# Two decoder blocks on one core: the running sum of the down products is kept by ScalarE copies and accumulating DMAs in place of VectorE adds

**Profile.** How to read it: one execution, slowest core, us unless ns; L and a number is a source line. 1 busy time by engine, 2 the same in 40 slices (tenths; PEclk the granted TensorE clock), 3 DMA queues, 4 the chain that set the end, 5 groups by cost and what they waited for, 6 DMA issues and landing times.

```text
span 2619.8 us, 32127 instructions
## 1 busy us (share of the span) xinstructions
PE 2549.2 (97%) x12009; PEld 2112.1 (81%) x12009; DVE 2035.3 (78%) x2101; ACT 1292.6 (49%) x1456; POOL 0.2 (0%) x4
## 2 busy tenths in 40 slices
PE   5999999899999999999999999999999999999998
PEld 4788778788888888878988888887888888888886
DVE  6868788888889888887446666565688888888886
ACT  5344564454445445445445445444655555455554
POOL 0000000000000000000000000000000000000000
PEclk8999999999999999999999999999999999999999
DMA  9979879977776656654854444555455665566664
GB/s 344 365 275 324 328 272 344 239 277 256 257 257 217 198 192 196 202 195 137 251 165 145 146 146 155 177 199 171 161 177 193 200 200 192 193 198 201 193 194 143
DMA packets 268686, 568.24 MB, mean 217 GB/s; under 512 B 10401, under 2 KB 47135, under 8 KB 259248
## 3 DMA queue, kind: packets, MB, share of 16 engines
q1 hardware_dynamic: 266530, 563.83, 63.8%
q10 hardware_dynamic: 2064, 3.15, 1.1%
HBM read 561.69 MB, written 5.24 MB: 216 GB/s over the span
## 4 chain that ended last, share of the span: by engine, by line
PE 86%; DVE 4%; ACT 2%; issue 1%; DMA 0%; DVEq 0%; ACTq 0%
PE bank L1504 16%; PE bank L1506 15%; PE bank L1505 15%; PE bank L1912 11%; PE bank L1914 10%; PE bank L1913 10%; DVE wl L2323 1%; ACT wh L728 1%; PE bank L1459 1%; PE bank L2143 1%; PE bank L1880 1%; PE bank L2091 1%; PE bank L2126 0%; DVE X L2509 0%; DVE ACC L2344 0%
## 5 line engine op out<-in xcount | busy, mean ns | idle before, releaser
L2323 DVE TENSOR_TENSOR wl<-raw,wh 128x2048 fp32r<-128x2048 f32 (+4 forms) x506 | 982.6, 1948 | 387.2 <-ACT wh L728 374.2
L728 ACT ACTIVATE wh<-raw 128x2048 fp32r<-128x2048 f32 (+4 forms) x362 | 678.8, 1875 | 947.6 <-PE bank L1506 667.0
L1504 PE MATMUL bank<-wh,XTh 128*128 128x512 f32 (+4 forms) x1368 | 531.3, 388 | 9.1 <-DVE wl L2323 8.1
L1506 PE MATMUL bank<-wh,XTl 128*128 128x512 f32 (+4 forms) x1368 | 521.0, 381 | 0.0
L1505 PE MATMUL bank<-wl,XTh 128*128 128x512 f32 (+4 forms) x1368 | 519.8, 380 | 0.0
L1912 PE MATMUL bank<-wh,XTh 128*128 128x512 f32 x920 | 363.5, 395 | 0.2
L1914 PE MATMUL bank<-wh,XTl 128*128 128x512 f32 x920 | 358.6, 390 | 0.0
L1913 PE MATMUL bank<-wl,XTh 128*128 128x512 f32 x920 | 358.2, 389 | 0.0
L1504 PEld LDWEIGHTS bank<-wh,XTh 128*128 128x128 f32 x1368 | 258.9, 189 | 59.1 <-DVE wl L2323 10.8
L1506 PEld LDWEIGHTS bank<-wh,XTl 128*128 128x128 f32 x1368 | 258.3, 189 | 43.6
L1505 PEld LDWEIGHTS bank<-wl,XTh 128*128 128x128 f32 x1368 | 259.1, 189 | 40.7 <-issue 0.5
(11 more groups left out here) (366 smaller groups left out, 2906.0 us busy)
## 6 DMA issues: line engine op xcount, KB each, us to landing
raw<-in_w_ada SPq DMA_DIRECT2D x64, 1024.0 KB, 5.4
raw<-in_w_in SPq DMA_DIRECT2D x48, 1024.0 KB, 5.1
raw<-in_w_ffn_gate SPq DMA_DIRECT2D x44, 1024.0 KB, 5.1
raw<-in_w_ffn_up SPq DMA_DIRECT2D x44, 1024.0 KB, 5.1
raw<-in_w_ffn_down SPq DMA_DIRECT2D x44, 1024.0 KB, 4.9
raw<-in_w_gate SPq DMA_DIRECT2D x44, 1024.0 KB, 5.0
raw<-in_w_up SPq DMA_DIRECT2D x44, 1024.0 KB, 5.1
raw<-in_w_down SPq DMA_DIRECT2D x44, 1024.0 KB, 5.0
```

The source lines that it names most:

```text
L728: act.activation(wh[:, st.lin % 2, 0:width], raw[:, st.raw % 4, 0:width], ACT.Copy).then_inc(hi_made, 1)
L1504: pe.matmul(out_, hi_t[:, k, rows], w[0][:, q, :], start=first and q == 0, stop=False)
L1506: mm = pe.matmul(out_, lo_t[:, k, rows], w[0][:, q, :], start=False, stop=last and q == n - 1)
L2323: return dve.tensor_tensor(out_, a, b, op)
```

**Old kernel.**

| | before |
|---|---|
| time, median of 3 runs | 2619.03 us (2618.97 to 2619.39) |
| time of the profiled execution | 2621.62 us |
| its span | 2619.8 us |
| mean granted clock of TensorE | 0.987 |
| TensorE busy | 2549.2 us (97%) |
| VectorE busy | 2035.3 us (78%) |
| ScalarE busy | 1292.6 us (49%) |
| GpSimd busy | 0.2 us |
| DMA, mean over the span | 217 GB/s |

**Computes.**

```python
D_MODEL, SEQ = 2048, 256
D_FF = D_FF_2 = 5632

def first_block(x, ...):
    ...
    h = rms_norm(x, g_pre_ffn[l]) * (1.0 + scale_f) + shift_f
    f = (jax.nn.silu(h @ w_ffn_gate[l]) * (h @ w_ffn_up[l])) @ w_ffn_down[l]
    x = x + gate_f * rms_norm(f, g_post_ffn[l])

def second_block(x, ...):
    ...
    h = rms_norm_2(x, ln_ffn_pre[l])
    y = (jax.nn.silu(h @ w_gate[l]) * (h @ w_up[l])) @ w_down[l]
    x = x + rms_norm_2(y, ln_ffn_post[l])
```

**Patch.** In the looped passes VectorE's `add` calls are gone. ScalarE copies the two banks of each down product into a staging tile `YT` (two buffers of 128 x 2 x 512 float32) right behind the cast of a slab, and signals `y_added`. GpSimd waits for that and begins a DMA that adds the 512 KB of `YT` to `ROWB` in place; it waits for each to land before it begins the next, and ScalarE waits for the one before the last before it fills a buffer of `YT` again. The first cast of a pass is moved to the end of the pass before it, in the same order. `YT` takes the place in memory where the gain row `G` and others lie, so the load of the gain comes behind the last of these DMAs. The last two pieces of each feed-forward are added by VectorE as before.

```diff
+Y_SENT = 4 * (FN - 2)
+        sink = sb("sink", [P, RB])
+        YT = at("YT", [P, 2, RB, 512], misc)
...
                 if extra:
                     bias_row(5)
-                    sp.wait_ge(S("weighed"), 4 * RB)
-                    load("post_in", G[:, :], A["g_post_ffn"].partition_broadcast(P))
...
                 parts_by_group(FN - 1, 2)
+                if extra:
+                    sp.wait_ge(S("y_landed"), 16 * Y_SENT + 32)
+                    load("post_in", G[:, :], A["g_post_ffn"].partition_broadcast(P))
                 part_down(FN - 2)
...
+            sp.wait_ge(S("y_landed"), 2 * 16 * Y_SENT + 32)
             load("gain_in", G[:, :], A["ln_ffn_post_2"].partition_broadcast(P))
... (ScalarE)
-                    hi()
                     if n.groups == 2:
                         group_hi(n, i, 0)
                         hi()
...
+                def y_taken(n, i):
+
+                    act.wait_ge(slab_used, st.lins(-2))
+                    act.wait_ge(S("y_landed"), i * 64 + (16 * (Y_SENT * k + n + 1)))
+                    for r in range(RB):
+                        act.activation(YT[:, n % 2, r, :], PB[((6, 7), (0, 1), (6, 7), (2, 3))[n][r]][:, :], ACT.Copy)\
+                            .then_inc(S("y_added"), 1)
+
                 chunk(0)
                 hi()
+                hi()
...
                         seven(sevens, i)
-                        for m in range(5):
+                        for m in range(6):
                             if m == 2:
                                 skip(per == 16)
                             hi()
+                            if m >= 2:
+                                y_taken(m - 2, i)
... (VectorE)
-                        add(0, i, st.lins(-1))
                         lo()
-                        add(1, i, st.lins(-1))
                         lo()
                         weight_sums(sevens, i + 1, 0, (0,), 1)
-                        add(2, i, st.lins(-1))
                         lo()
                         weight_sums(sevens, i + 1, 0, (1,))
-                        add(3, i, st.lins(-1))
                         weight_sums(sevens, i + 1, 0, (3,))
...
                 lo()
+                dve.wait_ge(S("y_landed"), 16 * Y_SENT * (k + 1) + 32)
                 add(0, FN - 2, st.lins(-1))
... (GpSimd)
+        @block.gpsimd
+        def _(pool):
+            for m in range(2):
+                pool.dma_start(sink[:, m:m + 1], A["const"][:, m:m + 1], allow_slow_non_contiguous=True).then_inc(S("y_landed"), 16)
+                pool.wait_ge(S("y_landed"), 16 * (m + 1))
+            for k in range(2):
+                for m in range(Y_SENT):
+                    i, n = m // 4, m % 4
+                    sent = Y_SENT * k + m
+                    pool.wait_ge(S("y_added"), 8 * (FN + 1) * k + 8 + 8 * i + 2 * n + RB)
+                    pool.dma_start(ROWB[:, :, 512 * n:512 * n + 512], YT[:, n % 2, :, :], accum_op=ALU.add).then_inc(S("y_landed"), 16)
+                    pool.wait_ge(S("y_landed"), 16 * (sent + 1) + 32)
```

More of the change, by code:

```diff
@@ L1192, in seven @@
                         hi()
+                def y_taken(n, i):
[4 more added lines that the diff above has]
+                            .then_inc(S("y_added"), 1)
                 chunk(0)
                 hi()
+                hi()
                 y_all = 8 * (FN + 1) * (k + 1)
+                act.wait_ge(S("weighed"), 4 * RB if k == 0 else 4 * RB * (POST.index("xo") + 1))
                 for sevens, first, last, per in SEVENS[k]:
```

**After the run.** Run time stayed within half a per cent, up by 0.28%.

| | before | after |
|---|---|---|
| time, median | 2619.48 us (2618.0 to 2623.18, 9 runs) | 2627.86 us (2625.3 to 2631.1, 9 runs) |
| ratio | | 1.0028, 95% interval 1.0019 to 1.0037 |
| time of the profiled execution | 2621.62 us | 2627.86 us |
| its span | 2619.8 us | 2625.8 us |
| first loop stretch | 604.7 us | 607.5 us |

The kernel became 0.28% slower. A loop stretch here is the time from the start of the first matmul of `wh` with `HTh` (the turned hidden piece of a looped pass or of the piece behind the loop) to the start of the last, as the listing of that tile gives it: 589.9 to 1194.6 and 1986.0 to 2584.5 us before, 588.7 to 1196.2 and 1988.2 to 2592.1 us after. The two stretches together grew by 8.2 us, about the 8.4 us of the medians; the rest of the profiled span was 2.2 us shorter than before.

A forecast was written before the change was run, and what follows sets the result against it. TensorE was taken to bound both feed-forward loops, so the removed adds, ScalarE's copies and the later bank hand-back were all hidden, leaving under 1 us of handling around the loops. Forecast: no change, 2620.0 us, range 2616 to 2650.

The forecast's parts named there:

- likeliest case: Whole kernel: no change, 2620.0 us, within 0.2% of the time before, chance 0.60.
- TensorE bounds both loops: Both feed-forward loops: TensorE busy 304.00 of 304.00 and 200.00 of 200.00 us, so only unloading VectorE cannot shorten them.
- ScalarE's copies fit into its gap: Each down slab: two copies of about 0.58 us behind the cast, leaving some 2.3 of 3.52 us idle.
- The banks are handed back later, but in time: Down slabs: banks returned about 3.1 us after use instead of 1.3; next writer comes 5.44 us or more later.
- An accumulating transfer of 512 KB lands in 5 to 8 us: Four times per looped pass, one at a time: landing estimated from a 1 MB load's 5.0 us.
- ScalarE waiting for its staging buffer: Fourth copy of a pass: waits only if two transfers exceed 16.3 us, with some 2 us of slack behind.
- A landing time of 5.0 us for a 1 MB weight slab: Weight loads: page value of 5.0 us, used to estimate the accumulating transfer at 5 to 8 us.
- the DMA shares of 0.71 and 0.61: DMA engines in the two loop stretches: share already in use, named in the open term of the accumulating transfer.
- "Within 0.2%" at 0.60: Whole kernel: time stays within 0.2% of before, chance 0.60, against faster 0.05 and slower 0.35.
- the range of 2616 to 2650 us: Whole kernel: range given around the expected 2620.0 us.
- The extreme of 2670 us: Both loops: accumulate lands in 11 us or so, ScalarE waits 5.7 us, about 3 reach TensorE in each of 18 iterations.

**Why the prediction was right in its bounds and wrong in its likeliest case.**

The main cause: the accumulating DMAs ran beside weight slabs that are fetched just in time. Two slabs of `w_up` or `w_ffn_up` in each pass (up slabs) are asked for only when a buffer comes free, one in the middle of the down slabs and one at their end. They had landed 5.1 us after their issue; beside the transfers the earlier one took 6.8 to 8.6 us in every pass, which VectorE could absorb but for a few tenths of a us, and the later one 7.7 to 9.2 us in 4 of 18. That was too late for VectorE and so for TensorE, which stood still for 6.1 us in these four; behind the longest of them, 2.33 us, it also ran at the lower clock for a while, about 1.5 us more. The loops lost 8.2 us in all.

What shows it is the change with its 72 transfers cut to 16 of 512 columns and all else left in place: it took 2620.95 us, beside 2619.65 before, the loops took 1203.1 us (1203.2 before), and TensorE's standstills were gone. So the bytes of the transfers are needed for the loss, and the copies, the later hand-back of the banks and the issues on GpSimd cost nothing by themselves. With VectorE's adds put back and the same bytes sent from one half of the staging tile to the other, the kernel took 2629.26 us. That agrees, with less weight: these transfers had 10432 packets in place of 19648, and all that its loops lost fell in the first, while the change lost 2.8 us in the first and 5.4 in the second.

- TensorE bounds both loops, so unloading VectorE gains nothing: right. VectorE lost 88.5 us of work and the gap behind its splits grew from 0.58 to 3.15 us of waiting, while TensorE had been busy all the time already.
- ScalarE's copies fit into its gap: right. A pair took 1.06 us (1.17 was said), 2.55 us of the gap remained, and the kernel with the short transfers shows no cost of them.
- The banks are handed back later, but in time: right; no wait of TensorE for a copy appears.
- An accumulating transfer of 512 KB lands in 5 to 8 us: right in size. It took 4.8 to 9.5 us, 6.4 in the median. The Trainium skill, "DMA: Bandwidth & Descriptors", section "Anatomy of one DMA", gives about 2.0 us plus the bytes at 436 GB/s for one issued by GpSimd, an estimate of 3.2 us here. The trace differs, and the measurement decides: two such transfers that ran with no load beside them, in a kernel that held them back to the end of a loop, took 4.81 and 4.82 us.
- Its price was looked for in the wrong place, and that is the step that failed: the one way in which the transfers could cost time was taken to be ScalarE waiting for its staging buffer. That wait was 2.5 us in sum, and it is harmless: with the third and fourth transfers held back in every pass it came to 24.1 us over both loops, and the second loop took 599.9 us, 1.4 more than before. The other direction was left out. A landing time of 5.0 us for a 1 MB weight slab was read from the page and kept as it was, though 37.75 MB were to go over the same engines; the DMA shares of 0.71 and 0.61 were named, but only as what might slow the transfer. In the 18 us of a pass in which the transfers bunch, the share was 1.02 after the change and 0.54 before. The Trainium skill, same page, section "Queues, rings and completion order", has each DMA engine take turns between the queues that have work for it, packet by packet; the trace agrees in so far as a load and a transfer that overlapped both slowed down, the load from 5.1 to 7.5 us and the transfer from 4.8 to 6.9.
- "Within 0.2%" at 0.60 and 2620.0 us was therefore wrong: 2627.86 us is 0.28% above the time before. That it lies in the range of 2616 to 2650 us is in part luck: the range was left open for slow transfers that stop ScalarE, and the time came in by another way. The extreme of 2670 us, from a stall of 3 us in each of 18 passes, didn't come.
- The clock wasn't in the sum at all. Behind the standstill of 2.33 us matmuls ran 0.43 us apart instead of 0.23, which added about 1.5 us; behind the other three (0.92, 1.10 and 1.71 us) the granted clock stayed at 1.00. The Trainium skill, "TensorE: Matmul & The Clock Gate", section "Back-to-back issue gap", puts the gap of a single matmul of 512 columns at 512 / 1.2 GHz, or 427 ns, at the lower level and about 216 ns at the higher; the trace agrees at the lower and has 227 ns at the higher (median from 2100 to 2250 us).

How much is lost isn't proportional to the bytes. With the first two of a pass's four transfers short the loops lost 0.9 us and with the last two short 1.8, with all of them whole 8.2. With the third held until the fourth was ready and both begun together, beside the later of the two slabs, the loops lost 15.7 us. With the third and fourth held back into the next pass (but for the last pass) the later slab landed in at most 5.9 us wherever they were held, and the earlier one took up to 9.2 us instead: 4.0 us in the loops, 2626.51 us in all, hardly better than the change. Passes that moved the same bytes without a slab beyond what VectorE absorbs took 64.0 to 64.1 us, as before the change. Why the later slab was hit in just those 4 passes of 18 isn't settled; in the one looked at, the third transfer took 6.0 us to land, against 5.0 in the pass before, and the fourth, begun 3.8 us after the slab's load, took 8.0 against 5.3.

**What to carry to other kernels.**

Before moving work onto DMA, look not at the mean share of the DMA engines but at the loads that have the least time between issue and first use: write down, for each, how late it may land. Here that margin can be read off. For the later slab TensorE's standstill was the landing time less 6.8 to 6.9 us in all 20 cases, over all kernels with the adds off VectorE; for the earlier one it was the landing time less 8.4 to 8.5 us in all 8 cases of over 0.2 us. Undisturbed, both landed in 5.1 us, and transfers that run beside them took more than that margin. Work taken off an engine that isn't the bottleneck buys only tolerance: an earlier slab of 8.8 us stopped TensorE for 2.0 us with the adds on VectorE and for 0.4 us without them, and the same change is what made the slabs late.

**What the runs showed of the hardware that was not expected.**

- Two streams on the DMA engines at a mean share of 0.75 to 0.87, but of 1.02 to 1.06 in the 18 us where they bunch, delayed single 1 MB loads from 5.1 to as much as 9.2 us, while the median over all 44 up slabs moved only from 5.1 to 5.3 or 5.2.
- Many packets with few bytes cost nothing: 19648 packets with 1.19 MB in place of 37.75 left the loops at 1203.1 us (1203.2 before). Whether the number of packets matters when the bytes are there isn't shown; with 10432 packets and the same bytes one kernel lost nothing in its second loop, but its transfers also began earlier.
- An accumulating transfer of 512 KB with no load beside it took 4.8 us to land, and in the change, with weight loads about, 6.4 us in the median and up to 9.5. One of 16 KB in short rows still took 4.5 us in the median, 2.5 to 7.0.
- Of TensorE's standstills in the loops of the change only that of 2.33 us was followed by a lower granted clock, 0.96 and 0.76 in the next two stretches of 6 us. In the kernel with the adds put back, standstills of 2.02 and 1.98 us were each followed by 0.76 in 7 us, and one of 1.99 us by 1.00. Behind one of 9.55 us the mean was 0.74 from 1170 to 1190 us, the idle time included.
